# Token mix of a hybrid decoder: gated transposes, output projection and sample state updates at other places of the step

**Trace summary.** The page is one execution under the profiler, slowest core; times in us unless marked ns, Lnnn a source line. Parts: engine busy times, 40 slices in busy tenths (PEclk is TensorE's granted clock), DMA queues, the critical chain, the costliest instruction groups (busy, mean ns, idle before and its releaser), DMA issues.

```text
span 1157.2 us, 20192 instructions; the slowest of 8 cores (1147.6 to 1157.2 us)
## 1 busy us (share of the span) xinstructions
PE 941.4 (81%) x6000; PEld 509.9 (44%) x6000; DVE 693.2 (60%) x1013; ACT 556.6 (48%) x1222; POOL 350.8 (30%) x567
## 2 busy tenths in 40 slices
PE   2577888888888888888686999999877789777796
PEld 2334555555555555554342444434433334333343
DVE  1733767676677777766766428862566643666632
ACT  2413666666666666655564315541444422444411
POOL 4013334333332333333332104430333321333310
PEclk9778889898888989888898899999999999999999
DMA  9971224122222222239759522012200012100012
GB/s 173 190 135 59 78 76 114 77 78 86 86 86 86 86 87 86 83 84 180 148 105 211 117 73 74 1 37 73 74 10 6 6 41 109 42 10 6 3 41 91
DMA packets 33130, 92.85 MB, mean 80 GB/s; under 512 B 3456, under 2 KB 9856, under 8 KB 33024
## 3 DMA queue, kind: packets, MB, share of 16 engines
q1 hardware_dynamic: 25632, 63.77, 16.2%
q0 software_dynamic: 7392, 27.79, 14.9%
HBM read 88.68 MB, written 30.65 MB: 103 GB/s over the span
## 4 chain that ended last, share of the span: by engine, by line
PE 43%; DVE 21%; issue 14%; ACT 11%; POOL 7%; DMA 2%; DVEq 1%; POOLq 0%; ACTq 0%
PE ps L1054 13%; PE ps L1018 7%; DVE cc L1642 7%; PE ps L720 7%; PE ps L874 5%; DVE cc L1645 4%; PE ps L701 4%; POOL mv L527 3%; ACT og L1155 2%; PE ps L712 2%; DMA RA_wfi<-w_fi 2%; PE ps L819 2%; DVE mv L1477 2%; ACT sq L1143 1%; ACT cc L1315 1%
## 5 line engine op out<-in xcount | busy, mean ns | idle before, releaser
L1018 PE MATMUL ps<-h2T,RA_wfi 128*128 128x512 bf16 x1280 | 302.0, 394 | 14.3 <-DMA RA_wfi<-w_fi 12.4
L720 PE MATMUL ps<-RA_win,hT 128*128 128x512 bf16 x816 | 191.6, 390 | 19.8 <-DVE rt L1433 12.5
L1018 PEld LDWEIGHTS ps<-h2T,RA_wfi 128*128 128x128 bf16 x1280 | 127.1, 101 | 168.8 <-issue 41.2
L1642 DVE SCALAR_TENSOR_TENSOR cc<-ps,convw,cc 128x511 f32<-128x511 f32 x176 | 131.0, 744 | 50.0 <-ACT carry L1320 47.3
L1054 PE MATMUL ps<-Wfo,actT 128*128 128x512 bf16 x704 | 154.9, 382 | 5.5 <-POOL actT L660 5.5
L1315 ACT ACTIVATE cc<-ps,convw 128x512 f32<-128x512 f32 x176 | 133.5, 779 | 40.9 <-PE ps L1018 39.5
L1645 DVE SCALAR_TENSOR_TENSOR cc<-ps,convw,cc 128x510 f32<-128x510 f32 x176 | 131.6, 748 | 18.7 <-DVE cc L1642 0.5
L1285 ACT ACTIVATE sgl<-cc 128x512 bf16<-128x512 f32 x88 | 55.5, 631 | 175.3 <-POOL cc L641 157.3
L660 POOL TENSOR_TENSOR actT<-cc,sgl 128x512 bf16<-128x512 f32 x88 | 102.3, 1163 | 96.7 <-DVE cc L1645 81.0
L720 PEld LDWEIGHTS ps<-RA_win,hT 128*128 128x128 bf16 x816 | 80.0, 100 | 114.5 <-issue 31.1
L1054 PEld LDWEIGHTS ps<-Wfo,actT 128*128 128x128 bf16 x704 | 69.2, 98 | 89.8 <-issue 9.0
(11 more groups left out here) (168 smaller groups left out, 1406.2 us busy)
## 6 DMA issues: line engine op xcount, KB each, us to landing
X<-x SPq DMA_DIRECT2D x18, 512.0 KB, 4.1
x1s<-X SPq DMA_DIRECT2D x17, 512.0 KB, 3.6
X<-x1s SPq DMA_DIRECT2D x17, 512.0 KB, 3.3
y<-X SPq DMA_DIRECT2D x17, 512.0 KB, 2.6
RA_win<-w_in POOLq DMA_DIRECT2D x8, 1024.0 KB, 36.8
Sin<-ss SPq DMA_DIRECT2D x16, 512.0 KB, 4.7
nss<-Sin SPq DMA_DIRECT2D x16, 512.0 KB, 4.8
RA_wfi<-w_fi POOLq DMA_DIRECT2D x8, 1024.0 KB, 23.4
```

The lines of the kernel that those rows point to most:

```text
L720: ins = e.matmul(bank(bk), lhsT=hT[i % 3][:, k, :], rhs=Win[:, m, k, :], start=k == 0, stop=k == 7)
L1018: ins = e.matmul(bank(f % 4), lhsT=w, rhs=h2T[:, :, k, :], start=k == 0, stop=k == 7)
L1642: k = own.mark(e.scalar_tensor_tensor(out=cv[:, 1:512], in0=up[:, 0:511], scalar=w1, in1=cv[:, 1:512], op0=ALU.mult, op1=ALU.add))
```

**Starting point.**

- median of 3 runs: 1164.46 us (1157.71 to 1171.99)
- the profiled execution: 1158.73 us, span of its slowest core 1157.2 us
- TensorE busy in the span: 941.4 us (81%)
- VectorE / ScalarE / GpSimd busy: 693.2 / 556.6 / 350.8 us
- granted TensorE clock, mean of that core: 0.921
- one step, from score product to score product: 28.76 us (325.98 to 354.74), 29.71 us (to 384.45)

**Task.**

```python
h = rmsnorm(x)
qa, fa, ia, ga, qb, kb, vb, gb = split(h @ w_in)          # 8 blocks of 512 columns, 4 heads each
f = lb + (1 - lb) * sigmoid(fa); k = 1 - f                # HGRN2 group: S = diag(f) S + k i^T, o = S^T q
oa = rmsnorm_per_head(hgrn2(qa, k, log(f), ia, state_a)) * silu(ga)
ob = groupnorm_per_head(retention(rope(qb), rope(kb) * 128**-0.5, vb, state_b)) * silu(gb)
x = x + concat(oa, ob) @ w_out
h = rmsnorm(x)                                            # then the FFN: up, conv of width 3, gate, down
c = causal_conv3(h @ w_ffn_in, state_conv) + conv_b; u, g = split(c)
x = x + (silu(g) * u) @ w_ffn_out
y = rmsnorm(x)
```

**Change tried.** The lists are put in another order. TensorE: the forget projection goes ahead of the score product; the rotary projections are split into q and k with the gated transposes of tile k1 between them, and the output projection follows them whole; the sample outer product goes from the end of the step to its middle, after the q projection, and waits for VectorE's state add (`d_S`), since both use banks S0 and S1. ScalarE: the copy of the gated transposes goes from the end of the step to the start of the next, between the tanh and the forget-gate activations; the eight scalings go behind the two silus and the k and q/k copies. VectorE: the gate product goes behind the next step's mask, rotary work ahead of the residual add, the sample add to mid step, the next tile's hT ahead of the k and q products, and the q product behind h2. The tail is shifted to match. The waits of the transposes T1 and T2 are those of the new order.

```diff
--- before.py
+++ after.py
@@ -577,10 +577,9 @@
 
             def tail(c):
 
-                if c == 1:
+                if c == 2:
+                    Ssc(15)
                     rs2(14)
-                elif c == 2:
-                    Ssc(15)
                     mvp(15)
                 elif c == 4:
                     mvp(16)
@@ -686,7 +685,7 @@
                     e.wait_ge(d_hT, i)
                 if i >= 3:
                     e.wait_ge(d_S, i - 2)
-                    e.wait_ge(d_us, units_thru(i - 2))
+                    e.wait_ge(d_us, units_thru(i - 1))
                 for k in range(8):
                     ins = e.transpose(out=eighthb(S0, k), in_=xn[:, k * 128:(k + 1) * 128], identity=identb)
                 ins.then_inc(t_xn, 1)
@@ -720,7 +719,7 @@
                     ins = e.matmul(bank(bk), lhsT=hT[i % 3][:, k, :], rhs=Win[:, m, k, :], start=k == 0, stop=k == 7)
                 return ins
 
-            def Pr(i):
+            def Prq(i):
                 if i == 0:
                     e.wait_ge(a_th, 2)
                 elif i < 3:
@@ -728,6 +727,8 @@
                 else:
                     e.wait_ge(a_qk, i)
                 rowproj(B, RQ, i)
+
+            def Prk(i):
                 if i == 0:
                     e.wait_ge(a_th, 3)
                 elif i >= 3:
@@ -848,6 +849,7 @@
 
                 e.wait_ge(a_xn2, k + 1)
                 e.wait_ge(d_S, min(k + 2, 16))
+                e.wait_ge(d_us, units_thru(min(k + 3, 16)))
                 if k >= 1:
                     e.wait_ge(d_h2, k)
                 for j in range(8):
@@ -901,9 +903,10 @@
                 e.wait_ge(d_vb, h + 1)
                 e.wait_ge(a_ktok, 1)
                 e.wait_ge(p_rp, 1)
-                e.wait_ge(d_hT, min(i + 2, NT))
-                if i >= 3:
-                    e.wait_ge(d_h2, i - 2)
+                if i == 1:
+                    e.wait_ge(d_scm, 1)
+                else:
+                    e.wait_ge(d_S, i - 1)
                 if u >= 1:
                     e.wait_ge(d_us, u)
                 for gi in range(2):
@@ -917,11 +920,14 @@
             for i in range(3):
                 Pf(i)
                 Pq(i)
-            Pr(0)
-            Pr(1)
+            Prq(0)
+            Prk(0)
+            Prq(1)
+            Prk(1)
             Pqk(0)
             PkT(0)
-            Pr(2)
+            Prq(2)
+            Prk(2)
             Pqk(1)
             PkT(1)
             q32T()
@@ -936,18 +942,22 @@
             su(0, 1)
             for i in range(2, 17):
                 k, k1 = i - 2, i - 3
-                Psc(i - 1)
                 if i > 2:
                     Pf(i)
-                    Py(k1, 0)
-                for u in units(i)[:1]:
+                Psc(i - 1)
+                for u in units(i):
                     so(u)
                 if i > 2:
+                    Prq(i)
+                    Pog(k1)
+                    Prk(i)
+                    Py(k1, 0)
                     Py(k1, 1)
-                    Pr(i)
                 Pu(k)
                 if i > 2:
                     Pq(i)
+                for u in units(i):
+                    su(u, i)
                 Po(k)
                 Pva(i)
                 Pvb(i)
@@ -957,25 +967,21 @@
                     T2(k1)
                 Pga(i)
                 Pgb(i)
-                for u in units(i)[1:]:
-                    so(u)
                 PkT(i)
                 Pqk(i)
-                for u in units(i):
-                    su(u, i)
-                Pog(k)
 
             def tail(c):
 
                 if c == 0:
                     Psc(16)
+                    Pog(14)
+                elif c == 1:
                     Py(14, 0)
                     Py(14, 1)
-                elif c == 1:
                     Pu(15)
                 elif c == 2:
                     Po(15)
-                elif c == 3:
+                elif c == 4:
                     T2(14)
                 elif c == 5:
                     Pog(15)
@@ -1078,6 +1084,7 @@
                 e.activation(out=th[:].rearrange("p h t -> p (h t)"), in_=bank(fbank(i)), func=AF.Tanh, scale=0.5).then_inc(a_th, 1)
 
             def ffx(i):
+
                 e.wait_ge(a_th, i + 1)
                 for h in range(4):
                     e.activation(out=ff[:, h, :], in_=th[:, h, :], func=AF.Identity, scale=c1[:, h:h + 1], bias=c0[:, h:h + 1]
@@ -1217,9 +1224,11 @@
                 k, k1 = i - 2, i - 3
                 if i > 2:
                     thx(i)
-                    ffx(i)
+                    ogTx(k1)
                 for u in units(i)[:1]:
                     sox(u)
+                if i > 2:
+                    ffx(i)
                 for u in units(i - 1):
                     rets(u)
                 if i + 1 < NT:
@@ -1233,31 +1242,27 @@
                 osq(k)
                 vax(i)
                 vbx(i)
-                onx(k)
-                for u in units(i)[1:]:
-                    cast(u)
                 gax(i)
                 gbx(i)
-                for u in units(i)[1:]:
-                    sox(u)
                 ktx(i)
                 qkx(i)
-                for u in units(i + 1)[:1]:
+                onx(k)
+                for u in units(i + 1):
                     cast(u)
-                ogTx(k)
 
             def tail(c):
 
                 if c == -1:
                     for u in units(16):
                         rets(u)
-                elif c == 1:
+                elif c == 0:
+                    ogTx(14)
+                elif c == 2:
+                    osq(15)
                     sq2(14)
-                elif c == 2:
-                    xn2x(14)
-                    osq(15)
                 elif c == 3:
                     onx(15)
+                    xn2x(14)
                     osq(16)
                 elif c == 5:
                     ogTx(15)
@@ -1558,52 +1563,53 @@
             upre(0)
             vb(0)
             upre(1)
+            uadd(0)
             for i in range(2, 17):
                 k, k1 = i - 2, i - 3
-                for u in units(i - 1):
-                    uadd(u)
                 for u in units(i):
                     vb(u)
                 mask(i - 1)
+                if k1 >= 0:
+                    ogx(k1)
                 if i > 2:
                     scan(i)
                     recip(i, 0)
+                    ropex(i)
                 if k1 >= 0:
                     x1x(k1)
+                Sadd(k)
                 if i > 2:
                     recip(i, 1)
-                Sadd(k)
-                if i > 2:
-                    ropex(i)
+                for u in units(i):
+                    uadd(u)
                 stats(k)
+                if i + 1 < NT:
+                    hTx(i + 1)
                 if i > 2:
                     kTx(i)
-                    qTx(i)
-                if i + 1 < NT:
-                    hTx(i + 1)
                 if k1 >= 0:
                     h2x(k1)
+                if i > 2:
+                    qTx(i)
                 for u in units(i + 1):
                     upre(u)
-                ogx(k)
 
             def tail(c):
 
                 if c == -1:
-                    for u in units(16):
-                        uadd(u)
+                    ogx(14)
                 elif c == 0:
                     mask(16)
+                elif c == 1:
                     x1x(14)
-                elif c == 1:
                     Sadd(15)
                 elif c == 2:
                     stats(15)
                 elif c == 3:
-                    h2x(14)
                     stats(16)
                 elif c == 4:
                     ogx(15)
+                    h2x(14)
                 elif c == 6:
                     ogx(16)
                     x1x(15)
```

**Predicted.** The bound was a closed loop between the engines in the token mix: 10.6, 17.1 plus 0.8, and 1.9 us sum to 30.4, taken as 31 us a step. With 24 us lost and about 6 won: 1182 us, between 1152 and 1210.

**Outcome.** Change in run time: +3.1%.

| | before | after |
|---|---|---|
| median of all runs | 1168.22 us (4 runs, 1157.71 to 1229.89) | 1196.12 us (4 runs, 1195.91 to 1199.56) |
| ratio | 1 | 1.0309, 95% interval 1.0249 to 1.0369 |
| profiled execution, span of its slowest core | 1158.73, 1157.2 us | 1199.56, 1198.0 us |
| granted TensorE clock, mean of that core | 0.921 | 0.924 |
| first to last prompt score mask, core 2 | 98.8 to 535.6 = 436.8 us, /15 = 29.1 | 99.2 to 570.5 = 471.3 us, /15 = 31.4 |

The ratio compares the four runs after with the two fast runs of before, 1157.71 and 1164.46 us; the other two, at 1171.99 and 1229.89 us, are left out as slow ones, a state in which the cores of one die show a lower granted clock. The change made the kernel slower by 3.1%, some 36 us of 1161.

A forecast was written before the change was run, and what follows sets the result against it.

The forecast's parts named there:

- three outcomes: Whole kernel: chances 0.12 for faster by over 2%, 0.48 for within 2%, 0.40 for slower by over 2%.
- The two old waits of TensorE: Token mix: TensorE waits for gated product and q/k copy, some 4.6 us a step, about 65 us over 14 steps.
- The length of the loop: Token mix step: the loop between engines sums to 30.4 us at full clock, taken as 31 us.
- 0.6 us for the clock: Query projection: sample-output idle may leave it at the lower clock, up to 1.7 us more; sum 30.4 taken as 31.
- The first leg: From the end of the q/k copy through scalings, cast, projection, transposes and copies until the scans are done: 10.6 us.
- VectorE's leg: VectorE's remaining list after the scans, ahead of the q product: 17.1 us plus some 0.8 us of gaps.
- the way back: Transpose and two copies back to the start of the loop: 1.9 us, 0.92 of it the q/k copy.
- VectorE's whole list up to the q product: After the scans VectorE has its whole remaining list ahead of the q product, 17.1 of 21.33 us busy a step.
- 14 steps at 1.7 us more, 24 us: Token mix: 14 full steps each 1.7 us longer, 24 us lost.
- 6 us won at the hand-over to the FFN: First up-projections no longer stand behind the last gate chain: about 6 us won.
- The statistics beside GpSimd: VectorE's small statistics stop being stretched beside GpSimd, 1.7 us a step; part of the strongest way to the other side.
- The way to the faster side: Statistics no longer stretched and clock stays up: step 28.3 us, kernel about 1145 us; faster by over 2% had chance 0.12.

**Why the prediction was right in direction and too small in size.**

The forecast was 1182 us with a range of 1152 to 1210 us; the kernel took 1196.12 us. The most likely of its three outcomes, within 2% (0.48), didn't come; slower by over 2% (0.40) did. The mechanism, a loop through the engines that closes elsewhere and is longer than the old step, is the one the runs show; its length and one gain outside it were mis-sized.

**The main cause.** Each step now runs through one chain that visits ScalarE, TensorE, ScalarE and VectorE in turn: after the q/k copy come the eight scalings, the cast of the sample state, the sample outputs, the query projection (the first of the two rotary projections), the gated transposes, their two copies and only then the forget-gate activations, on which VectorE's scans and its whole list up to the q product hang; from there the transposes and copies lead back. A full step grew from 29.3 to 32.1 us in the mean of the eight cores. Two runs show it. With the cast alone moved out of the chain, to between the two silus, the kernel took 1155.09 us and the step 29.0 us, and the ratio to the kernel before fell from 1.0309 to 0.9977; with the forget-gate activations alone put back ahead of the copies it took 1150.80 us and the step 28.9 us, ratio 0.9941. Either link broken gives back more than the whole loss.

**The two old waits of TensorE go, but buy nothing: right.** They were 33.7 and 17.8 us between 110 and 530 us. New ones of 41.3 us (sample outer product for the state add) and 30.9 us (sample outputs for the cast) took their place.

**The length of the loop, 31 us: mis-sized, 32.1 us.** The forecast added 30.4 us at full clock from three legs, and 0.6 us for the clock. In the step that starts with the scalings at 375.38 us:

| leg | forecast | this step | mean of 14 steps, core 4 |
|---|---|---|---|
| scalings to the end of the scans (387.32 us) | 10.6 | 11.9 | 11.6 |
| VectorE from there to the end of the q product (405.55 us) | 17.9 | 18.2 | 18.3 |
| transposes and copies back to the next scalings (408.02 us) | 1.9 | 2.5 | 2.3 |

The first leg was summed well at full clock: in the six steps in which the query projection ran at full clock it took 10.5 to 10.8 us. In this step scalings 2.53 and cast 0.95 us were as summed, and the excess is mostly TensorE's clock: the query projection took 2.74 us, against 1.67 us in the step before (348.63 us) and 3.19 us in the one after (413.28 us). The sum had named this as up to 1.7 us on top and the point forecast took 0.6 of it; over the 14 steps the leg is 1.0 us above its sum. VectorE's leg and the way back were each summed 0.4 us too short; on the way back that is about the 0.51 us that passed between the end of the q product and the start of the k transposes (406.06 us), for which the sum had no term.

**VectorE's whole list up to the q product is in the loop: right.** Its list is nearly dense; what gaps there are come from the squares of ScalarE (1.17 us here). With the q product put ahead of h2, work of 1.13 us leaves this leg, and the step lost 0.6 to 1.7 us on the eight cores, 1.2 us in the mean.

**14 steps at 1.7 us more, 24 us: mis-sized.** Between the first and the last scans lie 13 distances, each 2.8 us longer, 37 us in all.

**6 us won at the hand-over to the FFN: wrong.** From the start of the last scan to the first up-projection it is 22.1 us before (507.8 to 529.9, core 1) and 19.3 us after (549.0 to 568.3, core 4), so 2.8 us; and from there to the end of those spans it took 2.4 us more (627.3 and 629.7 us). In the mean of the eight cores the time from the last scan to the end of the span is 646.8 us before and 646.3 us after, so the change won 0.5 us there. Why the later stages gave the gain back was not tested. Against the 24 minus 6 us of the forecast stand some 37 us in the mean of the spans. This term and the step's length are the whole error.

**The statistics beside GpSimd.** The way to the faster side, 1145 us, needed two small operations of VectorE to shrink by 1.7 us a step. They did only in part: the median of the first fell from 1.05 to 0.69 us, and the second stayed at 1.00 us.

**What a rival reading would have said.** The longest wait of TensorE in the new profile is the one for the state add, 41.3 us. With the cast moved, that wait stayed at 3.3 us a step and the loss was gone; with the sample outer product put back at the end of the step, the wait was gone and the ratio still 1.0253, while TensorE stood 50.2 us instead of 9.8 us at the k transposes. It was slack in front of a chain that ran elsewhere.

**A second rival, the clock.** It is part of the loss, inside the chain, but not the whole of it. On core 4 the six steps whose query projection ran at full clock took 30.7 to 31.3 us from scalings to scalings, the other eight 32.4 to 33.9 us. So even at full clock the new loop is some 1.8 us longer than the old step of 29.3 us; the steps with slow projections raise the mean by another 1.1 us. The clock of the whole mix says little: with the cast moved it was 0.91, as good as the 0.90 of the changed kernel, and the loss was gone.

**What stays open.** Both links were broken one at a time; how much shorter the step gets with both was not tried, nor what sets the 29.0 and 28.9 us of those runs. The price of the lower clock in the query projection is read off the steps, not taken by a run of its own.

**What to carry to other kernels.**

Moving the instruction that an engine waits for is worth only what the closed loop through all engines allows: before a reordering, walk the new lists once around a step, with every wait that an in-order engine meets on the way, and compare the sum with the step. Count the hand-overs between the engines too, and take the old and the new step between the same points. An operation that feeds a long chain (here four small activations that start a third engine's list) must not stand behind one that waits for a round trip to another engine. Where a wait is long but its removal only lengthens the next one on the same engine, it is mostly slack (here 0.5 us a step came back of 3.2); the links to look for are those whose removal shortens the period.

**What the runs showed of the hardware.**

Two statistics operations on 4 elements per partition are held up beside GpSimd. In the kernel after, GpSimd and VectorE at the same moments:

```profile
398.04 1.15 POOL L521 TENSOR_TENSOR qtok<-rt,rt 128x512 bf16<-128x512 bf16 x1
399.14 1.15 POOL L522 TENSOR_TENSOR ktok<-rt,rt 128x512 bf16<-128x512 bf16 x1
```

```profile
398.54 0.67 DVE L1476 TENSOR_SCALAR mv<-mv 128x4 f32<-128x4 f32 x1
399.31 1.00 DVE L1478 SCALAR_TENSOR_TENSOR mv<-mv 128x4 f32<-128x4 f32 x1
400.42 0.16 DVE L1481 TENSOR_TENSOR mv<-mv,tab 128x4 f32<-128x4 f32 x1
```

The first ends at 399.21 us where the GpSimd sum ends at 399.19, the second at 400.31 where the next ends at 400.29, and the third, with GpSimd idle, takes 0.16 us. Before the change the same two took 1.05 and 1.00 us. The Trainium skill, page "SBUF — State Buffer", section "Who interferes with whom", says that VectorE and GpSimd share one pair of ports as an exclusive lock, that a VectorE operation in a two-port mode and a GpSimd instruction block each other for the whole instruction, and that a VectorE operation with two inputs from SBUF contends with a GpSimd instruction that reads SBUF. This trace agrees: the two small operations end 0.02 us behind the GpSimd instruction beside which they started, and took 0.67 and 1.00 us.

Equal waits of TensorE were not followed by equal clocks. In the kernel after, the query projection in two neighbouring steps, by stretch: length, busy time of TensorE's matmuls, its weight loads, VectorE, ScalarE and GpSimd with their instructions, granted clock, DMA share, GB/s:

```profile
348.60:350.30 1.70, 1.67 (x10) 0.85 (x10) 0.00 (x0) 0.00 (x0) 0.00 (x0) 1.00 0.03 10
379.90:382.60 2.70, 2.67 (x9) 1.06 (x9) 0.00 (x0) 0.00 (x0) 0.00 (x0) 0.59 0.02 6
```

The first ran at the full clock of 2.4 GHz, the second mostly at 1.2 GHz. Shortly before, ahead of the sample outputs, TensorE had waited 2.44 and 2.41 us for the cast, with a granted clock of 1.00 during both waits. What decides between the two is not shown here.

The low stretches lie at other places of the step in each order of the lists. Between 110 and 530 us the matmuls of 128 columns of the forget projection took 296 ns in the mean before the change and 226 ns after it, those of the plain q projection 219 ns both times, and the projections of 512 columns 379 and 428 ns; with the cast moved they took 219, 219 and 415 ns. With the forget-gate activations put back first, the clock granted between 110 and 530 us was 0.95, against 0.90 both before and after the change.
